# Two-layer diffusion backbone: context convolution taps on GpSimd, a root on 128 columns, weights stored in contiguous runs

## The diff under test

1. The 62 taps over the context tokens leave VectorE in the first layer. GpSimd does each as a product and a sum, in the order's new `PTAP` places, between its loads of `w_ada`. The long taps on VectorE get other places.
2. The attention's norm: for all tiles but a layer's last two, the sum of squares goes to 128 columns in four groups of partitions, ScalarE takes its logarithm and exponential there, and the result goes to DRAM and back, broadcast to all partitions as 512 columns.
3. `SCALE`, `NORM`, `ROOT` and `LAST` stand at other steps: in the first attention all four later, in the second only `LAST`, and for context tiles six more steps later.
4. The host lays out `w_ada`, `w_in`, `w_out` and the FFN weights so that what one DMA reads for a partition is one run.

```diff
--- before.py
+++ after.py
@@ -125,11 +125,25 @@
 LA = 2
 SLOT, S_COST, PV_COST, SUM_COST, TURN_COST = 10, 2, 2, 1, 2
 NE = 10
-SCALE_AT, NORM_AT, ROOT_AT, LAST_AT = 11, 15, 17, 19
-TAPS_AT = ((0, 3, 4, 5, 6, 7, 8, 9, 14, 15, 16, 17), (4, 5, 6, 8, 9, 14, 15, 16))
+SCALE_AT, NORM_AT, ROOT_AT, LAST_AT = (14, 11), (18, 15), (20, 17), (30, 26)
+CTX_LATER = 6
+TAPS_AT = ((4, 6, 7, 9, 10, 12, 13), (4, 5, 6, 8, 9, 14, 15, 16))
+TAPS_FIRST = (0, 1, 2, 3, 5, 8, 11)
+PTAP_EVERY = 4
+
+
+def narrow_root(l, tn):
+
+    return tn < len(att_tiles(l)) - 2
+
+
+def narrow_no(l, tn):
+
+    return sum(narrow_root(ll, t) for ll in range(l) for t in range(len(att_tiles(ll)))) + tn
...
 NWA = 3
 MODS0 = 4
-MOD_AT = ((0, 11), (6,))
+MOD_AT = ((6, 11), (6,))
...
             out.append(("TAKE", tn))
             if tn < len(tiles) - 1:
-                pend.extend([[SCALE_AT, ("SCALE", tn)], [NORM_AT, ("NORM", tn)], [ROOT_AT, ("ROOT", tn)], [LAST_AT, ("LAST", tn)]])
+                late = CTX_LATER if len(tiles[tn][2]) == NCB else 0
+                pend.extend([at[l] + late, (what, tn)] for at, what in ((SCALE_AT, "SCALE"), (NORM_AT, "NORM"), (ROOT_AT, "ROOT"), (LAST_AT, "LAST")))
...
-        if ki in TAPS_AT[l] and taps < len(taps_dve(l)):
+        if (ki in TAPS_AT[l] or (l == 0 and tn == 0 and ki in TAPS_FIRST)) and taps < len(taps_dve(l)):
             out.append(("TAP", taps))
             taps += 1
+        if k % PTAP_EVERY == 1 and ptaps < len(taps_pool(l)):
+            out.append(("PTAP", ptaps))
+            ptaps += 1
...
-def conv_segs(l):
-    return [(0, 1024), (1024, 1024)] + ([(N, NC)] if l < DEPTH - 1 else [])
+def conv_segs():
+    return [(0, 1024), (1024, 1024)]
 
 
 def taps_dve(l):
 
-    return [(c, j, t0, W) for c in range(2) for j in range(CONV_K) for t0, W in conv_segs(l)]
+    return [(c, j, t0, W) for c in range(2) for j in range(CONV_K) for t0, W in conv_segs()]
+
+
+def taps_pool(l):
+
+    return [(c, j, N, NC) for j in range(CONV_K) for c in range(2)] if l < DEPTH - 1 else []
...
-    w_ada_d = din("w_ada", [DEPTH, D, 6 * D]); vecs_d = din("vecsT", [128, 384])
-    w_in_d = din("w_in", [DEPTH, D, INW]); lamv_d = din("lamv", [DEPTH, 4, 64])
+    w_ada_d = din("w_ada", [DEPTH, NPIECE, 128, KD * 512]); vecs_d = din("vecsT", [128, 384])
+    w_in_d = din("w_in", [DEPTH, NWP, 128, KD * 256]); lamv_d = din("lamv", [DEPTH, 4, 64])
     subln_d = din("subln_g", [DEPTH, 128]); wf_d = din("wfbd", [128, DEPTH, 4, 128])
-    wco_d = din("w_conv_out", [DEPTH, 256, 256]); w_out_d = din("w_out", [DEPTH, D, D])
-    w1_d = din("w_ffn1", [DEPTH, D, DFF]); w3_d = din("w_ffn3", [DEPTH, D, DFF]); w2_d = din("w_ffn2", [DEPTH, DFF, D])
+    wco_d = din("w_conv_out", [DEPTH, 256, 256]); w_out_d = din("w_out", [DEPTH, 128, KD * D])
+    w1_d = din("w_ffn1", [DEPTH, 128, KD * DFF]); w3_d = din("w_ffn3", [DEPTH, 128, KD * DFF]); w2_d = din("w_ffn2", [DEPTH, 128, NFF * D])
...
+    root_d = nc.dram_tensor("root", [2, 4, 128], F32).ap()
...
+    rootq = [AV(TA + 12288 + 512 + i * 512, (128,), F32) for i in range(2)]
+    ptap = [AV(156928 + i * 1024, (NC,), F32) for i in range(2)]
...
-                e.matmul(u.ap, lhsT=ones_bf, rhs=sqb[n_tile(l, tn) % 2], start=True, stop=True).then_inc(u.filled, 1)
+                sq = sqb[n_tile(l, tn) % 2]
+                if narrow_root(l, tn):
+                    for g in range(4):
+                        ins = e.matmul(u.ap[32 * g:32 * g + 32, 0:128], lhsT=ones_bf[:, 0:32], rhs=sq[:, g * 128:(g + 1) * 128], start=True, stop=True, tile_position=(0, 32 * g))
+                    ins.then_inc(u.filled, 1)
+                else:
+                    e.matmul(u.ap, lhsT=ones_bf, rhs=sq, start=True, stop=True).then_inc(u.filled, 1)
 
...
+                if t0 >= N:
+                    w.wait_ge(p_tap.sem, p_tap.after(len(taps_pool(l)) - 1))
...
+                if narrow_root(l, tn):
+                    e.activation(out=lnb[:, 0:128], in_=u.ap[:, 0:128], func=AF.Ln, scale=1.0 / 128, bias=epsT[:, 0:1]).then_inc(u.emptied, 1)
+                    w.wait_ge(u.emptied, u.after)
+                    n_q = narrow_no(l, tn)
+                    if n_q >= 2:
+                        w.wait_ge(st_root.sem, st_root.after(n_q - 2))
+                    e.activation(out=rootq[n_q % 2], in_=lnb[:, 0:128], func=AF.Exp, scale=-0.5).then_inc(*a_rs.one())
+                    return
+                w.wait_ge(st_root.sem, st_root.after(narrow_no(l, ATT_T[l] - 2) - 1))
...
+                if narrow_root(l, arg):
+                    w.wait_ge(ld_root.sem, ld_root.after(narrow_no(l, arg)))
...
-            e.dma_start(out=wa_buf(i), in_=w_ada_d[l, :, pc * 512:(pc + 1) * 512].rearrange("(k p) n -> p k n", p=128)).then_inc(*landed.one())
+            e.dma_start(out=wa_buf(i), in_=w_ada_d[l, pc].rearrange("p (k n) -> p k n", k=KD)).then_inc(*landed.one())
-                e.dma_start(out=w_in[:, :, pc * 256:(pc + 1) * 256], in_=w_in_d[l, :, pc * 256:(pc + 1) * 256].rearrange("(k p) n -> p k n", p=128)).then_inc(*ld_win[pc].one())
+                e.dma_start(out=w_in[:, :, pc * 256:(pc + 1) * 256], in_=w_in_d[l, pc].rearrange("p (k n) -> p k n", k=KD)).then_inc(*ld_win[pc].one())
...
-                for i in range(MODS0 + 1, 2 * NPIECE):
+                for i in range(MODS0 + 1, MODS0 + NWA):
                     load_wa(i)
+                for what, arg in att_order(l):
+                    if what == "MOD" and arg + NWA < 2 * NPIECE:
+                        load_wa(arg + NWA)
+                    elif what == "PTAP":
+                        c, j, t0, W = taps_pool(l)[arg]
+                        wt, z = tap_in(l, c, j, t0, W)
+                        acc = accs[c][:, t0:t0 + W]
+                        if j:
+                            if arg >= 4:
+                                w.wait_ge(p_tap.sem, p_tap.after(arg - 2))
+                            e.tensor_scalar(out=ptap[c], in0=z, scalar1=wt, scalar2=None, op0=ALU.mult).then_inc(*p_prod.one())
+                            w.wait_ge(p_prod.sem, p_prod.after(arg - 2))
+                            w.wait_ge(p_tap.sem, p_tap.after(arg - 2))
+                            e.tensor_tensor(out=acc, in0=acc, in1=ptap[c], op=ALU.add).then_inc(*p_tap.one())
+                        else:
+                            e.tensor_scalar(out=acc, in0=z, scalar1=wt, scalar2=vT[:, R_CB + c:R_CB + c + 1], op0=ALU.mult, op1=ALU.add).then_inc(*p_tap.one())
...
-                e.dma_start(out=w_out[:, k, :], in_=w_out_d[l, k * 128:(k + 1) * 128, :]).then_inc(*ld_wout.one())
+                e.dma_start(out=w_out[:, k, :], in_=w_out_d[l, :, k * D:(k + 1) * D]).then_inc(*ld_wout.one())
...
-                e.dma_start(out=w1b[:, :, 0:cw], in_=w1_d[l, :, g0 * 128:g0 * 128 + cw].rearrange("(k p) n -> p k n", p=128)).then_inc(*ld_w1[gi % 2].one())
-                e.dma_start(out=w3b[:, :, 0:cw], in_=w3_d[l, :, g0 * 128:g0 * 128 + cw].rearrange("(k p) n -> p k n", p=128)).then_inc(*ld_w3[gi % 2].one())
-                e.dma_start(out=w2b[:, 0:gn, :], in_=w2_d[l, g0 * 128:g0 * 128 + cw, :].rearrange("(j p) n -> p j n", p=128)).then_inc(*ld_w2[gi % 2].one())
+                e.dma_start(out=w1b[:, :, 0:cw], in_=w1_d[l, :, KD * g0 * 128:KD * (g0 * 128 + cw)].rearrange("p (k n) -> p k n", k=KD)).then_inc(*ld_w1[gi % 2].one())
+                e.dma_start(out=w3b[:, :, 0:cw], in_=w3_d[l, :, KD * g0 * 128:KD * (g0 * 128 + cw)].rearrange("p (k n) -> p k n", k=KD)).then_inc(*ld_w3[gi % 2].one())
+                e.dma_start(out=w2b[:, 0:gn, :], in_=w2_d[l, :, g0 * D:(g0 + gn) * D].rearrange("p (j n) -> p j n", j=gn)).then_inc(*ld_w2[gi % 2].one())
...
+                elif what == "ROOT" and narrow_root(l, arg):
+                    n_q = narrow_no(l, arg)
+                    w.wait_ge(a_rs.sem, a_rs.after(n_tile(l, arg)))
+                    if n_q >= 2:
+                        w.wait_ge(ld_root.sem, ld_root.after(n_q - 2))
+                    e.dma_start(out=root_d[n_q % 2], in_=rootq[n_q % 2][0:128:32, :]).then_inc(*st_root.one())
+                    w.wait_ge(st_root.sem, st_root.after(n_q))
+                    if n_tile(l, arg):
+                        w.wait_ge(d_att.sem, d_att.after(n_tile(l, arg) - 1))
+                    e.dma_start(out=rsb.rearrange("p a b -> p (a b)"), in_=root_d[n_q % 2].rearrange("g q -> (g q)").partition_broadcast(128)).then_inc(*ld_root.one())
...
```

More of the change, by code:

```diff
@@ L140, in att_order @@
     steps, tiles = att_steps(l), att_tiles(l)
-    half, last_half, free_at = [], -9, {}
+    half, last_half, ptaps = [], -9, 0
     def emit(ev):
@@ L436, in build_program @@
     st_rcp, ld_rcp = signal("st_rcp", 16), signal("ld_rcp", 16)
+    st_root, ld_root = signal("st_root", 16), signal("ld_root", 16)
     ld_dft = [signal("ld_dft%d" % i, 16) for i in range(NKF)]
@@ L450, in build_program @@
     d_zn, d_y = (signal(n_) for n_ in ("d_zn", "d_y"))
+    p_prod, p_tap = signal("p_prod"), signal("p_tap")
     p_fill, p_rope = (signal(n_) for n_ in ("p_fill", "p_rope"))
```

(20 more changed lines are left out.)

## The program it belongs to

```python
D_MODEL, BATCH, SEQ, DEPTH, CTX_LEN, CONV_K = 1024, 8, 2048, 2, 256, 31
...
def rms_norm(x, g):
    xf = x.astype(jnp.float32)
    y = xf * lax.rsqrt(jnp.mean(xf * xf, axis=-1, keepdims=True) + EPS)
    return (y * g.astype(jnp.float32)).astype(x.dtype)

def diff_attention(q1, q2, k1, k2, v, lam):
    scale = ATTN_QK_DIM ** -0.5
    s1 = jnp.einsum('bhqd,bhkd->bhqk', q1, k1, preferred_element_type=jnp.float32) * scale
    s2 = jnp.einsum('bhqd,bhkd->bhqk', q2, k2, preferred_element_type=jnp.float32) * scale
    p = jax.nn.softmax(s1, axis=-1) - lam * jax.nn.softmax(s2, axis=-1)
    return jnp.einsum('bhqk,bhkv->bhqv', p.astype(v.dtype), v)
...
def conformer_conv(u, conv_w, conv_b, ln_g, ln_b, w_pw2):
    b, n, _ = u.shape
    a, gate = jnp.split(u, 2, axis=-1)
    z = a * jax.nn.sigmoid(gate)
    z = lax.conv_general_dilated(z, conv_w[:, None, :].astype(z.dtype), window_strides=(1,),
                                 padding=[(CONV_K // 2, CONV_K // 2)],
                                 dimension_numbers=('NWC', 'WIO', 'NWC'),
                                 feature_group_count=CONV_WIDTH) + conv_b
    zf = z.astype(jnp.float32).reshape(b, n, CONV_GROUPS, CONV_GROUP_DIM)
    mu = jnp.mean(zf, axis=-1, keepdims=True)
    var = jnp.mean(jnp.square(zf - mu), axis=-1, keepdims=True)
    zn = ((zf - mu) * lax.rsqrt(var + EPS)).reshape(b, n, CONV_WIDTH)
    zn = zn * ln_g.astype(jnp.float32) + ln_b.astype(jnp.float32)
    return jax.nn.silu(zn).astype(u.dtype) @ w_pw2

def hybrid_mixer(h_lat, h_ctx, cos, sin, w_in, lq1, lk1, lq2, lk2, subln_g, w_fourier,
                 conv_w, conv_b, ln_g, ln_b, w_conv_out, w_out, layer_idx, need_ctx_out):
    lam_init = 0.8 - 0.6 * math.exp(-0.3 * layer_idx)
    lam = (jnp.exp(jnp.sum(lq1.astype(jnp.float32) * lk1.astype(jnp.float32)))
...
    q1l, q2l, k1l, k2l, vl, ufl, ucl = project(h_lat)
    q1c, q2c, k1c, k2c, vc, ufc, ucc = project(h_ctx)
...
    o_lat = blocked_diff_attention(rope(q1l), rope(q2l), k1_all, k2_all, v_all, lam)

    def finish(o_attn, uf, uc):
        o = rms_norm(o_attn, subln_g) * (1.0 - lam_init)
        b, h, n, dv = o.shape
        o = o.transpose(0, 2, 1, 3).reshape(b, n, h * dv)
        yf = fourier_mix(uf, w_fourier)
        yc = conformer_conv(uc, conv_w, conv_b, ln_g, ln_b, w_conv_out)
        return jnp.concatenate([o, yf, yc], axis=-1) @ w_out
...
def swiglu(h, w1, w3, w2):
    return (jax.nn.silu(h @ w1) * (h @ w3)) @ w2

def reference(...):
    ...
    for l in range(DEPTH):
        last = l == DEPTH - 1
        mod_lat = (jax.nn.silu(c) @ w_ada[l] + b_ada[l])[:, None, :]
        mod_ctx = (jax.nn.silu(c_ctx) @ w_ada[l] + b_ada[l])[None, None, :]
        sh1, sc1, g1, sh2, sc2, g2 = jnp.split(mod_lat, 6, axis=-1)
        csh1, csc1, cg1, csh2, csc2, cg2 = jnp.split(mod_ctx, 6, axis=-1)
        h_lat = rms_norm(x, norm1_g[l]) * (1.0 + sc1) + sh1
        h_ctx = rms_norm(ctx, norm1_g[l]) * (1.0 + csc1) + csh1
        y_lat, y_ctx = hybrid_mixer(h_lat, h_ctx, cos, sin, w_in[l], lam_q1[l], lam_k1[l], lam_q2[l], lam_k2[l],
                                    subln_g[l], w_fourier[l], conv_w[l], conv_b[l], conv_ln_g[l], conv_ln_b[l],
                                    w_conv_out[l], w_out[l], l, not last)
        x = x + g1 * y_lat
        h_lat = rms_norm(x, norm2_g[l]) * (1.0 + sc2) + sh2
        x = x + g2 * swiglu(h_lat, w_ffn1[l], w_ffn3[l], w_ffn2[l])
        if not last:
            ctx = ctx + cg1 * y_ctx
            h_ctx = rms_norm(ctx, norm2_g[l]) * (1.0 + csc2) + csh2
            ctx = ctx + cg2 * swiglu(h_ctx, w_ffn1[l], w_ffn3[l], w_ffn2[l])
    return rms_norm(x, final_g)
```

## Baseline

| what | us |
|---|---|
| median of 3 runs (2311.03 to 2338.03) | 2311.27 |
| profiled execution, time / span of the slowest core | 2316.81 / 2315.3 |
| TensorE busy | 2091.7 (90%) |
| VectorE busy | 1300.4 (56%) |
| ScalarE busy | 1089.3 (47%) |
| GpSimd busy | 179.3 (8%) |

### One profiled run, no edit

One profiled execution on the slowest core, in us unless ns is written; L12 is line 12 of the kernel. 1 busy time (PEld: TensorE's weight loads), 2 busy tenths in 40 slices (PEclk: granted clock), 3 DMA queues, 4 the chain that ended last, 5 costly groups with the idle time before them and its releaser, 6 DMA issues.

```text
span 2315.3 us, 41317 instructions; the slowest of 8 cores (2295.0 to 2315.3 us)
## 1 busy us (share of the span) xinstructions
PE 2091.7 (90%) x14947; PEld 972.5 (42%) x15112; DVE 1300.4 (56%) x1768; ACT 1089.3 (47%) x1396; POOL 179.3 (8%) x193
## 2 busy tenths in 40 slices
PE   1899788899899999999994999999989899999996
PEld 1345334343444545545451444333334344444442
DVE  1454688897564444434553555888874544344446
ACT  2464689799574111111112657999975611111124
POOL 2222000000200000000002231000010000000000
PEclk9999899899999999999996999999999999999998
DMA  9910866442733033021129202000137023202203
GB/s 169 158 55 10 120 102 102 84 77 54 209 96 55 1 55 45 11 42 16 27 110 204 71 29 47 29 29 29 37 104 195 12 44 55 42 14 42 42 1 146
DMA packets 90915, 160.18 MB, mean 69 GB/s; under 512 B 4312, under 2 KB 73440, under 8 KB 85856
## 3 DMA queue, kind: packets, MB, share of 16 engines
q0 software_dynamic: 77456, 73.93, 22.4%
q1 hardware_dynamic: 13264, 83.60, 10.7%
HBM read 213.48 MB, written 17.97 MB: 100 GB/s over the span
## 4 chain that ended last, share of the span: by engine, by line
PE 67%; ACT 16%; issue 6%; DMA 5%; DVE 4%; POOL 1%; ACTq 0%; DVEq 0%; another core or an unknown queue 0%; SPq 0%; POOLq 0%
PE ps L904 27%; PE ps L920 13%; ACT arena L1067 12%; PE ps L605 5%; PE ps L881 4%; PE ps L674 3%; PE ps L636 3%; PE ps L654 2%; DMA arena<-w_ada 2%; PE ps L617 2%; DMA arena<-rcp 1%; PE ps L565 1%; PE ps L628 1%; PE ps L706 1%; ACT arena L977 1%
## 5 line engine op out<-in xcount | busy, mean ns | idle before, releaser
L904 PE MATMUL ps<-arena 128*128 128x512 bf16 (+1 forms) x3107 | 655.5, 368 | 13.7 <-ACT arena L1176 10.2
L1067 ACT ACTIVATE arena<-ps 128x1024 bf16<-128x1024 f32 x580 | 556.6, 1024 | 48.1 <-PE ps L654 40.4
L1176 ACT ACTIVATE arena<-ps 128x512 f32<-128x512 f32 (+1 forms) x198 | 113.1, 573 | 797.4 <-PE ps L904 797.3
L904 PEld LDWEIGHTS ps<-arena 128*128 128x128 bf16 x3168 | 310.8, 98 | 350.3 <-issue 17.7
L1460 DVE TENSOR_TENSOR arena<-ps,arena 128x512 bf16<-128x512 f32 (+1 forms) x198 | 130.6, 661 | 501.6 <-PE ps L904 484.6
L674 PE MATMUL ps<-arena 64*128 64x512 bf16 x2296 | 346.0, 385 | 2.7 <-issue 1.9
L920 PE MATMUL ps<-arena 128*128 128x512 bf16 (+1 forms) x1556 | 331.5, 368 | 4.5 <-DVE arena L1476 3.0
L1476 DVE SCALAR_TENSOR_TENSOR arena<-ps,s_modT,arena 128x512 f32<-128x512 f32 (+1 forms) x432 | 297.6, 718 | 35.9 <-PE ps L920 11.5
L1364 DVE SCALAR_TENSOR_TENSOR arena<-arena,s_vT 128x1024 f32<-128x1024 bf16 (+1 forms) x300 | 317.1, 1117 | 0.0
L654 PE MATMUL ps<-arena 64*128 64x256 bf16 x2320 | 232.3, 278 | 53.8 <-ACT arena L1067 35.1
L920 PEld LDWEIGHTS ps<-arena 128*128 128x128 bf16 x1584 | 154.5, 98 | 174.2 <-issue 7.5
(11 more groups left out here) (112 smaller groups left out, 1435.4 us busy)
## 6 DMA issues: line engine op xcount, KB each, us to landing
arena<-w_ada POOLq DMA_DIRECT2D x24, 1024.0 KB, 11.9
arena<-w_ffn POOLq DMA_DIRECT2D x24, 1024.0 KB, 17.5
arena<-rcp SPq DMA_DIRECT2D x34, 512.0 KB, 4.3
arena<-xT SPq DMA_DIRECT2D x8, 2048.0 KB, 13.7
arena<-xs SPq DMA_DIRECT2D x8, 2048.0 KB, 12.8
arena<-w_in POOLq DMA_DIRECT2D x18, 512.0 KB, 49.1
arena<-w_ffn POOLq DMA_DIRECT2D x12, 768.0 KB, 12.3
arena<-dft SPq DMA_DIRECT2D x6, 1453.5 KB, 13.4
```

What stands on the lines that cost most here:

```text
L904: ins = e.matmul(u.ap[:, 0:W], lhsT=wb[:, k, jj * 128:(jj + 1) * 128], rhs=h2T[:, k, t0:t0 + W], start=(k == 0), stop=(k == KD - 1))
L1067: e.activation(out=Ebufs[n_s % NE], in_=ps.pair(u.bank), func=AF.Exp, scale=0.125).then_inc(u.emptied, 1)
```

## Timing with the edit

New time over old: 1.0222, so slower.

The changed kernel takes 2366.41 us (median of 4 runs, 2358.64 to 2372.47) against 2312.09 us: a ratio of 1.0222, with a 95% interval of 1.0177 to 1.0268. It is slower, by some 50 us (whether by more than 2% the interval leaves open); the forecast was 2287 us.

The account below looks back on a forecast made before the run. Both attentions were taken as paced by ScalarE's exponentials. Terms 9 + 11 + 12 - 5 + 2 = 29 us, taken as 24 for overlap in the first attention, gave 2287 us, range 2264 to 2308.

Parts of the forecast that it names:

- 11 us that ScalarE would save in the first attention: First attention: logarithm and exponential on 384 fewer columns save 0.68 us a tile, 11 us in 16 tiles.
- The rival: First attention: root's DRAM trip waits 2 to 3 us in 16 tiles; about 2330 us; slower by over 2%: 0.03.
- Lighter VectorE, 12 us: First attention: 62 context taps leaving VectorE and the later scale return perhaps a third of ScalarE's 37 us idle, 12 us.
- Five late taps, a cost of 5 us: After the first attention's last tile: five long taps without places hold up the convolution's means, plus 5 us.
- The narrow root in the second attention, 9 us: Second attention: logarithm and exponential on 384 fewer columns save 9 us in 14 tiles, nearly all on its path.
- Contiguous weights, 2 us at the start, and no gain in the FFNs: Kernel's start, loads of w_ada: 2 us saved; nothing in the FFNs, where TensorE is busy throughout.

## Review

### Why the prediction was wrong

The main cause of the loss is the trip of the narrow root through DRAM in the first attention. With the root alone wide again there, and the whole rest of the change in place, the kernel takes 2313.86 us, against 2366.41 with the trip and 2312.76 for the kernel before on the same chip: the trip costs 52.5 us net, and the gains and losses of the rest cancel.

**The trip was left out of the sum.** The forecast counted 11 us that ScalarE would save in the first attention, and took the trip as free; it named the trip's waits only as a rival, with 2 to 3 us in each of 16 tiles and 2330 us, after the 30.4 us in 12 waits for the reciprocals. The rival's mechanism was the right one, its size was not: VectorE waited 83.2 us for the root in 13 waits, 6.4 us each. The 11 us are seen in no run: taking the wide root back there gave that saving up, and still gained 52.5 us. Two things made the root's waits longer than the reciprocals'. The root step stands 20 steps after the take and the next tile's take 18, so the root's store is issued behind the 512 KB broadcast of that tile's reciprocals (5.2 to 6.5 us for 2 KB in the six tiles of the chain between 300 and 460 us). And its own broadcast then met the loads of w_ada (7 to 12 us, where the second attention's take 3.0 to 3.3). With the w_ada loads at an eighth of their bytes the kernel took 2326.76 us, 40 less. With the steps of the second attention, which put the root ahead of that broadcast, it took 2340.87 us, 26 less, and the reciprocals became late in its place. Neither share is a price of its own, since the parts act together. The numbers for it stood in the profile before, in its chain at the first attention's start:

```profile
253.29 6.31 DMA rcp<-arena
259.66 6.56 DMA arena<-rcp
```

A store of 6.31 us and a broadcast of 6.56 us are a trip of 12.9 us at least, against the 10 steps of some 1.15 us that the root's trip was given. The Trainium skill, DMA: Bandwidth & Descriptors, section "Anatomy of one DMA", gives a DMA on GpSimd's path a fixed part of some 2 us, whatever its size. Here, from SyncE's queue, a store took 1.6 us at the least and the root's broadcast 3.0, and they grew to 6.5 and 12.0 us beside other traffic.

**The rival named TensorE's stall behind VectorE, but not the ring.** It had TensorE stall behind VectorE's wait, and that happened; its price was the bare wait. The waits come round, though: the late root holds the next tile's scale and square, TensorE's sum of squares waits for the square, the scores stand behind the sum, and the next take comes later too. TensorE waited 51.0 us for the square. With VectorE's last step, which takes the root, moved from 30 to 36 steps after the take and the same transfers issued, the kernel took 2330.97 us: 35 us came back from one number.

**Lighter VectorE, 12 us: wrong.** 62 context taps and the waits for the reciprocals left VectorE, and a third of ScalarE's idle time was to come back with them. With the wide root, where no trip hides it, VectorE waited 0.3 us for reciprocals (30.4 before), and ScalarE idled 48.5 us ahead of its exponentials against 43.6 before. Nor was VectorE as light as forecast: over 220 to 650 us its busy time fell from 324.6 to 317.3 us, not by the 28.6 us of the 60 taps in that stretch, because four groups of its instructions took 22.1 us longer beside GpSimd's taps (a long tap 1365 ns against 1276, a product of 1024 columns 1401 against 1221). What holds TensorE's scores in that kernel was not settled; a kernel with the root wide and the context taps on VectorE, which would show what the moved taps are worth, was not run.

**Five late taps, a cost of 5 us: right.** The forecast had five long taps of VectorE left over behind the last tile, with the convolution's mean waiting for them. The chain after shows them between the last tile's end and the first mean:

```profile
636.80 1.26 DVE arena L1411 x2
...
641.50 1.29 DVE arena L1411
642.92 2.05 PE ps L792 x2
```

From 636.80 to 642.79 us VectorE does nothing but taps, 6.0 us, and TensorE's mean (L792) starts right after.

**The narrow root in the second attention, 9 us: right.** Logarithm and exponential fell from 682 and 631 ns to 363 and 309, 0.64 us a tile, 9.0 us in 14 tiles; ScalarE idled only 3.9 us ahead of its exponentials, 4.6 before, so a saving on ScalarE can show in full there. The stretch from the projection's end to the FFN shrank by 12.2 us, 353.6 against 365.7; no run undid the narrow root in the second attention alone, so the share of it is read from these rows.

**Contiguous weights, 2 us at the start, and no gain in the FFNs: right in kind.** The start of the chain went from 40.58 us of w_ada to 32.88 us of x, but the projection ended 4.8 us earlier after the change and 0.6 with the wide root (202.58 and 206.78 us against 207.35). A later piece of w_ada landed in 12.5 us, 11.9 before, although the packets on GpSimd's queue halved, from 77456 to 37520. By the Trainium skill, DMA: Bandwidth & Descriptors, section "Queues, rings and completion order", a DMA engine takes turns between its queues packet by packet. From that one would expect larger packets to hold small transfers longer. The traces lean that way: with w_ada alone in 2 KB runs again the longest landing of a root was 9.2 us, against 12.0 in the changed kernel, 12.4 with the context taps back on VectorE and 13.2 with the last step later; but the time, 1.0197 (1.0143 to 1.0252) against 1.0222 (1.0177 to 1.0268), does not decide it.

**GpSimd's taps are not the cause, but they are not free.** With the context taps back on VectorE and the narrow root kept, the ratio was 1.0212 (1.0162 to 1.0263), no different, and VectorE's long taps took 1271 ns again, not 1345. What the slower VectorE costs where no trip hides it was not measured.

The sum, then: the second attention gave 12 us; in the first, the changes other than the trip cost 8 us (380.4 against 372.4 from the projection's end to the first mean), 6 of them the late taps; the trip cost 52.5 us more.

### What to carry to other kernels

Before a value is sent through DRAM to be broadcast, look where its issue stands on its queue: what is issued just ahead of it and what else loads then. The price is not the trip's quiet latency (some 5 us here) but the trip in the place where it will run (13 to 18 us here while w_ada was loading). The same trip was waited for by nobody in one attention and cost 52 us in the other. And where an engine works in order, a transfer that is awaited must have slack in steps for its slowest landing, not its median. And what moves to GpSimd is not wholly gone from VectorE: look at the length of VectorE's other instructions too.

### What the runs showed of the hardware

A 256 KB broadcast load from DRAM landed in 3.0 to 3.3 us with no w_ada load on its way, in 7.0 to 7.7 us beside one 1 MB load on GpSimd's queue, and in 11.8 to 12.0 us where a second one was issued within 1.5 us behind it. A 2 KB store took 1.6 us at its fastest, with no 512 KB broadcast just ahead of it on the queue. Behind one it took 5.2 to 6.5 us while w_ada was loading, and 2.5 to 4.0 us in three tiles without such a load.

GpSimd took 1450 ns (mean) for a product and 883 ns for a sum of 256 columns, 2.3 us for a tap that VectorE does in one instruction of 476 ns. Over 220 to 650 us VectorE's long taps took 1345 to 1391 ns (means) in the six kernels with GpSimd's taps beside them, and 1276 and 1271 ns in the two without. Beside them VectorE's square of 512 columns took 983 ns instead of 692, while its copies and reciprocals out of the accumulators did not change (1223 and 1747 ns).

TensorE's granted clock was lower where it worked less. In 250 to 430 us it was busy for 134.2 us of 180 at a mean of 0.87 of full speed, a mix of its levels of 2.4 and 1.2 GHz; before it was busy for 152.4 us at 0.93, and with the root wide again for 153.9 us at 0.99. Its value products took 408 ns on average in the first attention, 391 before.
